# The second feed-forward product in seven half products

### What is the reference?

```python
h = rmsnorm(x, g_pre_ffn) * (1.0 + scale2) + shift2
up, ffn_conv_new = causal_dwconv(h @ w_up, ffn_conv_prev, ffn_conv_w)
a, b = split(up, 2, axis=-1)
y = (gelu(a) * b) @ w_down              # (1088, 2816) @ (2816, 1024)
x = x + gate2 * rmsnorm(y, g_post_ffn)
```

### Which lines change?

`ffn_down` is written anew. For the prompt tokens the product is cut into quadrants, A = activations (512 tokens by 11 slices), B = `w_down` (11 slices by 512 columns), and computed by Strassen's scheme in Winograd's form: seven products P1, P2, P5, P6, P3, P7, P4 of 11 steps each. VectorE makes the sums of quadrants, keeps them in `S` and `T`, and combines the products; ScalarE makes all high parts; GpSimd only does the small part of the normalisation. The sample tokens are multiplied plainly in the steps of P1, P2 and P3, where the quadrants of B pass unsummed. The stage before loads two first steps instead of one, and a buffer of the first stage (`w_raw`) stays allocated and also serves two later stages and as the buffer of `w_up`.

```diff
+        RING, LEAD, EARLY = 4, 2, 2
+        HF = KF // 2
+        N = SEQ // 2
+        TH = N // P
+        P1, P2, P5, P6, P3, P7, P4 = range(7)
+        LAST = 7 * HF
+        BANKS = 6
...
+        LOADS = {P1: ((A0, quad_a, 1, 1), (B0, quad_b, 1, 1), (B1, quad_b, 1, 2)),
+                 P2: ((A0, quad_a, 1, 2), (B0, quad_b, 2, 1), (A1, quad_a, 2, 2)),
+                 P5: ((A1, quad_a, 1, 1), (B1, quad_b, 2, 2)),
+                 P6: ((A1, quad_a, 1, 2), (B1, quad_b, 2, 1)),
+                 P3: ((B0, quad_b, 2, 2), (A0, quad_a, 1, 1), (A1, quad_a, 2, 1)),
+                 P7: ((B0, quad_b, 2, 2), (B1, quad_b, 1, 2)),
+                 P4: ((A0, quad_a, 2, 2),)}
...
+                if g - RING < HF:
+                    f = g - RING
+                    sp.dma_start(S[:, f], quad_a(2, 1, f)).then_inc(fill_in, 16)
...
         @block.tensor
...
             for g in range(LAST):
+                p, f, k = step(g)
+                end = f == HF - 1
                 pe.wait_ge(lo_set, g + 1)
+                for n in range(TH):
+                    if f == 0 and TH * p + n >= BANKS:
+                        evicted(pe, *divmod(TH * p + n - BANKS, TH))
+                    t = slice(n * P, (n + 1) * P)
+                    for m, (x, y) in enumerate(((a_hi, b_hi), (a_hi, b_lo), (a_lo, b_hi))):
+                        last = pe.matmul(bank(p, n)[:], x[:, k, t], y[:, k], start=(f == 0 and m == 0), stop=(end and m == 2))
...
+                if p == P1:
...
+                    sample(f, 1, x_hi[:, f % 2], x_lo[:, f % 2], f == 0, False).then_inc(xmm, 1)
+                    last = sample(f, 0, b_hi[:, k], b_lo[:, k], f == 0, False)
+                elif p == P2:
...
+                    last = sample(HF + f, 0, b_hi[:, k], b_lo[:, k], False, end)
+                elif p == P3:
+                    last = sample(HF + f, 1, b_hi[:, k], b_lo[:, k], False, end)
                 last.then_inc(mm, 1)
...
         @block.scalar
...
+                act.activation(a_hi[:, k], a, ACT.Copy).then_inc(ah_set, 1)
+                b = factor_b(act, g)
+                act.activation(b_hi[:, k], b, ACT.Copy).then_inc(bh_set, 1)
...
         @block.vector
         def _(dve):
             def part(g):
...
+                dve.wait_ge(ah_set, g + 1)
                 after(dve, mm, g - RING + 1)
+                dve.tensor_tensor(a_lo[:, k], a, a_hi[:, k], ALU.subtract)
+                dve.wait_ge(bh_set, g + 1)
+                dve.tensor_tensor(b_lo[:, k], b, b_hi[:, k], ALU.subtract).then_inc(lo_set, 1)
...
+                if p == P1:
+                    dve.wait_ge(xh_set, f + 1)
+                    dve.tensor_tensor(x_lo[:, f % 2], b1, x_hi[:, f % 2], ALU.subtract).then_inc(xlo_set, 1)
+                    dve.tensor_tensor(T[:, f], b1, raw_b(g), ALU.subtract).then_inc(t_set, 1)
+                elif p == P2:
+                    dve.wait_ge(fill_in, 16 * (f + 1))
+                    dve.tensor_tensor(S[:, f], S[:, f], a1, ALU.add).then_inc(s_set, 1)
+                elif p == P5:
+                    dve.tensor_tensor(S[:, f], S[:, f], a1, ALU.subtract).then_inc(s_set, 1)
+                    dve.tensor_tensor(T[:, f], b1, T[:, f], ALU.subtract).then_inc(t_set, 1)
+                elif p == P6:
+                    dve.tensor_tensor(S[:, f], a1, S[:, f], ALU.subtract).then_inc(s_set, 1)
+                    dve.tensor_tensor(T[:, f], T[:, f], b1, ALU.subtract).then_inc(t_set, 1)
+                elif p == P3:
+                    dve.wait_ge(lo_set, g + 1)
+                    dve.tensor_tensor(S[:, f], a0, a1, ALU.subtract).then_inc(s_set, 1)
...
+            def evict(p):
+                left, right = out[:, 0], out[:, 1]
+                for n in range(TH):
+                    x = bank(p, n)[:]
+                    complete(dve, p, n)
...
+                    elif p == P6:
+                        ins = dve.tensor_tensor(right[:, n, 0], x, right[:, n, 0], ALU.add)
...
+                    else:
+                        ins = dve.tensor_tensor(right[:, n, 0], right[:, n, 0], x, ALU.subtract)
+                    ins.then_inc(ev_dve, 1)
+                for n in range(TH):
+                    if p == P6:
...
+                        dve.tensor_tensor(left[:, n, 1], right[:, n, 0], right[:, n, 1], ALU.add).then_inc(u4_set, 1)
+                    elif p == P7:
...
+                        dve.tensor_tensor(right[:, n, 1], right[:, n, 0], right[:, n, 1], ALU.add).then_inc(c22_set, 1)
...
+            for g in range(LAST):
+                p, f, k = step(g)
+                if g + 1 < LAST:
+                    third(g + 1)
+                part(g)
...
+                if f == LEAD - 1 and p - 1 in EV_DVE:
+                    evict(p - 1)
+                if p == P7 and f in (4, 6, 8, 10):
+                    finish(f // 2 - 2)
+                if p == P4 and f == 1:
+                    finish(SAMPLE)
+            evict(P4)
+            for q in range(SAMPLE + 1, TILES):
+                finish(q)
```

More of the change, by code:

```diff
@@ L2391, in _ @@
             sp.wait_ge(s_set, 4 * (KF - 1))
[L2392 to L2395, removed]
+            for i in range(2):
+                c = slice(i * SEQ // 2, (i + 1) * SEQ // 2)
+                sp.dma_start(K.w_down_first[:, c], K.w_down_d[i, :, 0:D // 2]).then_inc(K.first_in, 16)
+                sp.wait_ge(K.y_kept[i], 16)
+                sp.dma_start(K.y_first[:, c], K.scr_y[i, :, 0:SEQ // 2]).then_inc(K.first_in, 16)
             store(KF - 2)
@@ L2788, in ffn_down @@
         sb = lambda n, s, d=F32: own.enter_context(nc.sbuf_tensor(n, s, d))
[L2789 to L2803, removed]
+        RING, LEAD, EARLY = 4, 2, 2
[5 more added lines that the diff above has]
+        BANKS = 6
+        ra = sb("fd_a", [P, RING, 2, N])
+        rb = sb("fd_b", [P, RING, 2, N])
+        a_hi, a_lo, b_hi, b_lo = (sb(n, [P, RING, N], F32R) for n in ("fd_ahi", "fd_alo", "fd_bhi", "fd_blo"))
+        x_hi, x_lo = (sb(n, [P, 2, N], F32R) for n in ("fd_xhi", "fd_xlo"))
+        out = sb("fd_out", [P, 2, TH, 2, N])
+        x1 = sb("fd_x1", [P, 2, D])
+        junk = sb("fd_junk", [P, D], BF16)
+        ss = sb("fd_ss", [P, 2, 4])
         mhalf = sb("fd_mhalf", [P, 1])
@@ L2814, in ffn_down @@
-        y_out = [sem(f"fd_y_out{n}") for n in range(TP)]
-        block = own.enter_context(nc.Block())
-        def source(g):
-            return (K.w_down_first, K.y_first) if g == 0 else (wd[:, g % RING], yr[:, g % RING])
-        def loads(g):
[L2822 to L2831, removed]
+        stack = sb("fd_stack", [P, NSAMP])
@@ new lines, in ffn_down @@
+        S = sb("fd_S", [P, HF, N])
+        T = sb("fd_T", [P, HF, N])
+        samp = sb("fd_samp", [P, KF, P], F32R)
+        samp_raw = sb("fd_samp_raw", [P, KF, NSAMP])
+        both = sb("fd_both", [P, D])
+        x1_back = S[:].rearrange("p f n -> p (f n)")[:, 0:TH * D].rearrange("p (t n) -> p t n", t=TH)
+        ps = [own.enter_context(nc.psum_tensor(f"fd_ps{i}", [P, N], F32)) for i in range(BANKS)]
+        ps_s = own.enter_context(nc.psum_tensor("fd_ps_s", [P, D], F32))
+        raw_in = [sem(f"fd_raw_in{k}") for k in range(RING)]
@@ new lines, in ffn_down @@
+        (g_in, fill_in, samp_in, samp_hi, samp_set, ah_set, bh_set, xh_set, lo_set, xlo_set, s_set, t_set, t3_set, mm, xmm, acc,
+         ev_act, ev_dve, u4_set, c22_set, sq_set, r_chain, r_set, out_chain, out_set, gg_set, half_set, both_set, stack_set,
+         fold_mm) = (sem("fd_" + n) for n in (
+             "g_in fill_in samp_in samp_hi samp_set ah_set bh_set xh_set lo_set xlo_set s_set t_set t3_set mm xmm acc "
+             "ev_act ev_dve u4_set c22_set sq_set r_chain r_set out_chain out_set gg_set half_set both_set stack_set fold_mm").split())
@@ new lines, in ffn_down, with quad_a, quad_b @@
+        y_out = sem("fd_y_out")
+        x_in = [sem(f"fd_x_in{q}") for q in range(2 * TH + 1)]
+        block = own.enter_context(nc.Block())
+        def quad_a(i, j, f):
+            return K.scr_y[f + HF * (j - 1), :, N * (i - 1):N * i]
+        def quad_b(i, j, f):
+            return K.w_down_d[f + HF * (i - 1), :, N * (j - 1):N * j]
+        A0, A1, B0, B1 = (ra, 0), (ra, 1), (rb, 0), (rb, 1)
+        LOADS = {P1: ((A0, quad_a, 1, 1), (B0, quad_b, 1, 1), (B1, quad_b, 1, 2)),
[5 more added lines that the diff above has]
+                 P4: ((A0, quad_a, 2, 2),)}
@@ new lines, in step, with landed, raw_a @@
+        def step(g):
+            p, f = divmod(g, HF)
+            return p, f, g % RING
+        def loads(g):
+            p, f = divmod(g, HF)
+            return [x for x in LOADS[p] if g >= EARLY or x[0] == B1]
+        def landed(eng, g):
+            eng.wait_ge(raw_in[g % RING], 16 * sum(len(loads(x)) for x in range(g % RING, g + 1, RING)))
+            if g < EARLY:
+                eng.wait_ge(K.first_in, 64)
+        def raw_a(g):
+            return K.y_first[:, g * N:(g + 1) * N] if g < EARLY else ra[:, g % RING, 0]
@@ new lines, in raw_b, with factor_a, factor_b @@
```

(286 more changed lines are left out.)

77 lines of the change are left out of this document (11 added, 66 removed).

### What does the profiler show before the change?

The page is one execution under the profiler, slowest core; times in us unless marked ns, Lnnn a source line. Parts: engine busy times, 40 slices in busy tenths (PEclk is TensorE's granted clock), DMA queues, the critical chain, the costliest instruction groups (busy, mean ns, idle before and its releaser), DMA issues. The chain is left out here.

```text
span 1832.4 us, 27729 instructions
## 1 busy us (share of the span) xinstructions
PE 1623.3 (89%) x10719; PEld 1423.1 (78%) x10719; DVE 971.5 (53%) x1601; ACT 595.1 (32%) x1003; POOL 776.0 (42%) x925
## 2 busy tenths in 40 slices
PE   5789988999688867999699559999999997989997
PEld 2568887899466645899587459999999996878886
DVE  1561017640455533555425577887777776554543
ACT  2432133231344442222323334334343333332321
POOL 1431022321000007775113579999999993111211
PEclk7899999999799887788799779999999998999999
DMA  8335532220411048422322212222222223855662
GB/s 331 132 101 192 163 97 83 74 84 15 139 61 38 21 136 227 101 76 74 130 87 92 67 35 77 77 72 88 78 77 77 72 83 104 266 199 186 213 217 100
DMA packets 129382, 208.11 MB, mean 114 GB/s; under 512 B 38197, under 2 KB 86373, under 8 KB 125923
## 3 DMA queue, kind: packets, MB, share of 16 engines
q1 hardware_dynamic: 126786, 197.42, 33.1%
q10 hardware_dynamic: 2464, 8.91, 1.3%
HBM read 163.26 MB, written 42.91 MB: 113 GB/s over the span
## 5 line engine op out<-in xcount | busy, mean ns | idle before, releaser
L2695 DVE SCALAR_TENSOR_TENSOR fu_tmp<-fu_zp,fu_cw,fu_tmp 128x1024 f32<-128x1024 f32 x88 | 150.2, 1706 | 76.0 <-ACT fu_tmp L2630 74.5
L2936 PE MATMUL fd_ps<-fd_whi,fd_yhi 128*128 128x512 f32 x396 | 124.1, 395 | 18.0 <-DVE fd_wlo L2994 13.4
L2440 PE MATMUL fu_ps<-fu_thi,fu_wlo 128*128 128x272 f32 (+2 forms) x672 | 139.1, 288 | 0.0
L2440 PE MATMUL fu_ps<-fu_thi,fu_whi 128*128 128x272 f32 (+2 forms) x672 | 139.0, 288 | 0.0
L2440 PE MATMUL fu_ps<-fu_tlo,fu_whi 128*128 128x272 f32 (+2 forms) x672 | 138.9, 288 | 0.0
L2472 POOL TENSOR_TENSOR fu_wlo<-fu_s,fu_whi 128x512 fp32r<-128x512 f32 x84 | 120.2, 1442 | 19.2 <-ACT fu_whi L2586 18.8
L2956 ACT ACTIVATE fd_whi<-fd_w 128x1024 fp32r<-128x1024 f32 x65 | 68.8, 1060 | 175.9 <-PE fd_ps L2936 146.9
L2936 PE MATMUL fd_ps<-fd_wlo,fd_yhi 128*128 128x512 f32 x396 | 123.2, 392 | 0.0
L2586 ACT ACTIVATE fu_whi<-fu_s 128x512 fp32r<-128x512 f32 x84 | 50.8, 629 | 215.6 <-PE fu_ps L2440 89.7
L2440 PE MATMUL fu_ps<-h_hi,fu_whi 128*128 128x272 f32 (+1 forms) x504 | 105.6, 291 | 14.8 <-POOL fu_wlo L2472 14.8
L2472 POOL TENSOR_TENSOR fu_wlo<-w_up_raw,fu_whi 128x512 fp32r<-128x512 f32 x67 | 109.6, 1637 | 9.7 <-ACT fu_whi L2586 9.7
(11 more groups left out here) (366 smaller groups left out, 3901.7 us busy)
## 6 DMA issues: line engine op xcount, KB each, us to landing
fd_w<-in_w_down SPq DMA_DIRECT2D x65, 512.0 KB, 3.9
wa<-in_w_ada SPq DMA_DIRECT2D x24, 1024.0 KB, 5.7
w_up_raw<-in_w_up SPq DMA_DIRECT2D x88, 256.0 KB, 2.6
scr_y<-fu_tmp SPq DMA_DIRECT2D x22, 544.0 KB, 4.6
fd_y<-scr_y SPq DMA_DIRECT2D x44, 192.0 KB
fp_w<-in_w_fm SPq DMA_DIRECT2D x15, 512.0 KB, 3.6
scr_qkv<-fp_y SPq DMA_DIRECT2D x9, 512.0 KB, 2.9
dr_stg<-scr_qkv SPq DMA_DIRECT2D x8, 576.0 KB, 5.9
```

What stands on the lines that cost most here:

```text
L2440: last = pe.matmul(lane_of(q, o)[:, n, 0:size], w[:, o, kk], part(low, kk, slice(c, c + size)), start=(kk == 0 and m == 0), stop=(kk == HK ...
L2695: one = dve.scalar_tensor_tensor(yp, a, w, yp, ALU.mult, ALU.add)
L2936: last = pe.matmul(ps[OUT_BANK[p][n]][:, c:c + 512], y[:, k, n * P:(n + 1) * P], w[:, k, c:c + 512], start=(f == 0 and m == 0), stop=(f == ...
```

### How long did it take before?

| what | value |
|---|---|
| time, median of 3 runs | 1833.17 us (1830.89 to 1834.62) |
| span of the profiled execution | 1832.4 us |
| mean granted TensorE clock over the span | 0.926 |
| TensorE busy (share of the span) | 1623.3 us (89%) |
| VectorE busy | 971.5 us (53%) |
| GpSimd busy | 776.0 us (42%) |
| ScalarE busy | 595.1 us (32%) |
| first matmul of `ffn_down` | at 1549.92 us |
| end of its last matmul | at 1821.44 us |

### Faster or slower?

Faster: a run takes 1.5% less time than it did.

The kernel takes 1806.74 us after the change (median of four runs, 1804.09 to 1809.62) against 1833.89 us for the kernel before beside it: a ratio of 0.985, 95% interval 0.9831 to 0.9869, 27 us faster. The forecast was 15 us faster, with the time inside its range.

A forecast was written before the change was run, and what follows sets the result against it. The prediction took TensorE to bound the changed stage: -30 (matmuls) - 5 (wait) + 15 (new waits) + 5 (end) = -15 us. It forecast 1818 us, from 1804 to 1834.

The forecast's parts named there:

- The main cause: Changed stage, bounded by TensorE: 132 of 1144 matmuls go, at 0.227 us each, 30 us less.
- The wait between passes: Second feed-forward product: the 4.7 us wait for the normalisation, where banks are reused, should go as six banks rotate; credited 5 us.
- One 128x512 pass takes 0.69 us: VectorE in the changed stage: about 285 passes, some 210 us; in P5 and P6 four (2.75 us) beside 2.72 us of matmuls.
- the waits built on it: TensorE waits: 6 us in P5 and P6, 2 us behind P6's combinations, 5 us behind P7's and the sample tile.
- The start: Start of the changed stage: 2 us of waits, counted within the 15 us of added waits.
- The end: Behind the last product: four tiles finished instead of three, each from a sum needing one more pass; about 4.5 us more.
- The transfers: Changed stage: transfers should just follow, quadrants making fewer bytes than before, though P1 asks for four 256 KB loads a step.
- The strongest way to slower: VectorE's 285 passes lose 0.15 us each, bounding the stage at about 250 us; kernel ends about 1842 us; slower 0.11.

### Why was the prediction right on the direction and short on the size?

**The main cause was named and its size was right.** The forecast put TensorE on the path through the whole stage and counted 132 matmuls less at 0.227 us, 30 us. Putting 132 matmuls back, as a fourth term of three products, brought back 28.2 us of the stage's trace, 29.6 us with the 1.4 us wait that this hid; the kernel was then at 1.0026 times its old time. The main cause of the 27 us gained is this: seven half products instead of eight leave 1012 matmuls where there were 1144, and nearly nothing else gets in their way.

**The wait between passes went as forecast, and it had cost more than its own time.** 5 us were credited for the wait where banks were reused; 4.7 us stood in the trace before and none after. Behind that wait the granted clock was at 0.50 for 4 us, in which ten matmuls started; at 1.00 the trace has 46 in 10 us. That is about 2 us more, an estimate from these counts, which the forecast did not credit. Windows of the kernel before:

```profile
1641.00:1645.00 4.00, 4.00 (x10) 3.09 (x10) 4.00 (x5) 0.00 (x0) 0.00 (x0) 0.50 0.15 41
1650.00:1660.00 10.00, 10.00 (x46) 8.29 (x45) 4.55 (x6) 3.18 (x3) 1.53 (x3) 1.00 0.67 225
```

**The step that failed is "One 128x512 pass takes 0.69 us", and the waits built on it.** From it the forecast had four passes, 2.75 us, beside 2.72 us of matmuls in P5 and P6, saw no slack, and charged 13 us of waits in the products (6 in P5 and P6, 2 behind P6's combinations, 5 behind P7's). Measured: 1.4 us, all in P4, behind P7's combinations and the sample tile. A pass's own duration is 0.69 us, but passes that are unheld, that is, wait for nothing but the pass ahead, start 0.60 us apart, so four cost 2.41 us and each step leaves 0.31 us to catch up with. The Trainium skill, page "Vector Engine (DVE) Microarchitecture Reference", section 5.2, gives 1.0417 ns per column and about 75 ns per instruction after queue overlap; for 512 columns that makes 0.608 us, an estimate from the page, and the trace agrees with 0.60 us. The trace before had it too: 16 passes with a mean of 686 ns are listed as busy for 10.3 us, less than their sum of 11.0. With the 44 sums of P5 and P6 left out, the time between the first matmul and the last stayed at 237.4 us; with one pass more a step it grew by 7.4 us, where passes of 0.69 us on a full engine would have made 15. So VectorE was near its limit but not at it, and the busy share of 98% told nothing of that. How much of the 11.6 us that were charged too much (13 less 1.4) comes from the price of a pass, and how much from the lead of two steps that was taken to be too short, was not separated.

**The start was priced too low.** 2 us were charged, and the first matmul came 5.1 us later. The two first steps have their own factors loaded by the stage before, but the first split also waits for the step's third load, which is issued in the new stage behind the load of the sample tokens. With that wait taken away the first matmul came 2.0 us behind the start of the stage instead of 7.6. The stage's trace gained 2 to 4 us of these 5.6, in two executions; in the times of the whole kernel no gain could be told.

**The end was about right:** 4.5 us charged, 5.4 us measured. The four tiles were taken at 2.5 us each, VectorE's own time; they run at 3.0 to 3.3 us, since the scaling factor of a tile comes late from GpSimd.

**The transfers were misread.** The forecast had the quadrants make fewer bytes than before; the profiles show 166.14 MB read from HBM in the kernel after and 163.26 MB before. It cost nothing that the trace shows between the first matmul and the last, where TensorE's only wait is the 1.4 us for VectorE.

**The sum.** -30 for the matmuls, -4.7 for the wait, +5.1 at the start, +1.4 of waits and +5.4 at the end make -22.8 us, against -23.6 us measured for the stage. Not in it are smaller things on both sides: the 2 us of lower clock behind the vanished wait; a wait of 0.7 us early in the stage before, which the forecast had counted as idle time ahead of it; and, the other way, about 1 us at the start (15 matmuls in the first 5.1 us before, 12 in 5.3 us after), so the sum holds to about 1 us. That the result still lay inside the forecast's range, 3 us from its fast end, is owed to the width of that range and to one error hiding part of another: 11.6 us of waits too many, 3.1 us too little at the start. The rest of the 27 us lies ahead of the stage or in the spread of the runs: the stage began 2.0 us earlier in the one trace after than in the one before, and with the same code ahead it began anywhere between 1537.0 and 1548.4 us in the seven traces with the new stage. Whether the buffer that now stays allocated moves the stages ahead was not tried.

**The strongest way to slower,** VectorE losing 0.15 us a pass and bounding the whole stage, asked for gaps that the trace does not have: in the dense steps the passes follow each other without any. Nor does its 1842 us come out of the forecast's terms: VectorE's 250 us in place of TensorE's 230 add 20 us to the 1805 us that are left without the 13 us of waits (1833 - 30 - 5 + 2 + 5), which is 1825 us and still faster than before.

### What carries over to other kernels?

Take the price of an instruction in a busy engine from the distance between starts of unheld neighbours (or from the engine's busy time over its count in a stretch where it never idles; a single line's group can hide it, as the 44 low parts here with their 30.2 us do), not from its mean duration; near a balance of two engines, here 2.41 or 2.75 us against 2.72, that decides whether a wait is forecast. A busy share of 98% does not yet say that an engine sets the pace; a bounding engine shows as a wait of the one behind it, and one pass more a step shows the room that is left. When work is moved so that results are finished from another memory, look again at who shares the path to it, above all in the tail, where nothing hides a small engine's delay.

### What did the runs show of the hardware?

GpSimd's one-column instructions stretch beside VectorE passes with two SBUF inputs. In the tail after the change its multiply-add took 0.93 us and its power 1.53 us: the first ended within 0.05 us of the VectorE pass beside it, the second 0.41 us behind the next one. The next tile's power, begun 0.13 us behind the end of a VectorE pass and with none beside it until its result was there, took 0.55 us again. Both took these short times, 0.19 and 0.55 us, in the tail before, where VectorE's scalings read PSUM. The Trainium skill, page "GPSIMD Engine Reference", section 1 (Specifications), says that GpSimd shares its SBUF interfaces with VectorE and contends with instructions that have two SBUF inputs; the trace agrees. This is seen in the traces alone, where GpSimd's spans are rough; no run took it apart.

After 17.75 us without a matmul TensorE's granted clock is 0.50 (1.2 GHz) for the first 5.3 us, and the first twelve matmuls start about 0.43 us apart; from then on it is 1.00 (2.4 GHz) to the last matmul. Windows of the kernel after:

```profile
1552.90:1558.20 5.30, 5.21 (x12) 4.14 (x13) 5.30 (x10) 3.04 (x6) 0.00 (x0) 0.50 1.07 326
1558.20:1790.40 232.20, 230.80 (x1005) 187.92 (x1003) 183.74 (x284) 101.97 (x179) 8.08 (x11) 1.00 0.70 231
```

Before the change the granted clock was 0.50 from 1641 to 1645 us, behind the 4.7 us wait, 0.93 in the next 5 us and 1.00 from 1650 us to the last matmul. Behind the 1.4 us wait after the change, in P4, it stayed at 1.00.
